# Tile 1's steps at lower expert numbers in a decode step with expert retrieval

**Trace summary.** How to read it: one execution, slowest core, us unless ns; L and a number is a source line. 1 busy time by engine, 2 the same in 40 slices (tenths; PEclk the granted TensorE clock), 3 DMA queues, 4 the chain that set the end, 5 groups by cost and what they waited for, 6 DMA issues and landing times.

```text
span 1724.0 us, 21666 instructions
## 1 busy us (share of the span) xinstructions
PE 1317.0 (76%) x7069; PEld 480.1 (28%) x7069; DVE 1165.6 (68%) x2798; ACT 807.1 (47%) x2337; POOL 645.7 (37%) x584
## 2 busy tenths in 40 slices
PE   9998978877878876778877777677777776677765
PEld 4454433333434421223222211111211111111110
DVE  2545657877666767677777777777766677667764
ACT  1424345865434445455555444455444445444443
POOL 0000234433444443444443444444444444444441
PEclk9999988887999978989898887878888878888866
DMA  9426699988999999999999999999999999999995
GB/s 354 162 98 247 233 363 393 419 352 308 419 420 421 420 373 401 422 401 420 421 420 420 421 421 422 421 421 422 421 420 422 421 404 422 422 421 421 421 421 233
DMA packets 99617, 657.88 MB, mean 382 GB/s; under 512 B 12640, under 2 KB 18144, under 8 KB 22944
## 3 DMA queue, kind: packets, MB, share of 16 engines
q0 software_dynamic: 83056, 604.28, 85.2%
q1 hardware_dynamic: 16448, 52.21, 8.0%
HBM read 653.24 MB, written 4.19 MB: 381 GB/s over the span
## 4 chain that ended last, share of the span: by engine, by line
DMA 42%; PE 28%; DVE 12%; ACT 9%; issue 6%; POOL 1%; SPq 0%; ACTq 0%; DVEq 0%; POOLq 0%
DMA R<-in_peer_uv,R 41%; PE ps L2085 11%; PE ps L1606 5%; DVE R L1526 5%; PE ps L1846 4%; ACT L935 2%; PE ps L1578 2%; POOL R L666 1%; ACT R L944 1%; ACT R L939 1%; ACT L843 1%; DMA R<-in_w_out 1%; DVE R L1313 1%; DVE R L1314 1%; DVE R L1316 1%
## 5 line engine op out<-in xcount | busy, mean ns | idle before, releaser
L2085 PE MATMUL ps<-R 64*64 64x512 f32 x4512 | 736.0, 733 | 360.1 <-ACT R L944 359.7
L666 POOL DMA_INDIRECT R<-in_peer_uv,R x564 | 630.1, 1117 | 856.1 <-PE ps L2085 782.7
L1526 DVE CUSTOM_DVE_ANT_0 R<-R 128x1024 f32<-128x1024 f32 x564 | 685.9, 1224 | 386.8 <-DMA R<-in_peer_uv,R 379.3
L935 ACT ACTIVATE R<-R 128x1 f32<-128x1 f32 x576 | 115.8, 201 | 605.6 <-DVE R L1526 604.8
L2085 PEld LDWEIGHTS ps<-R 64*64 64x64 f32 x4512 | 135.0, 150 | 710.9 <-ACT R L944 627.8
L944 ACT ACTIVATE R<-R 128x64 f32<-128x64 f32 x576 | 200.4, 348 | 54.3 <-ACT R L939 1.1
L1846 PE MATMUL ps<-A,R 128*128 128x256 f32 (+1 forms) x640 | 224.2, 475 | 0.0
L939 ACT ACTIVATE R<-R 128x1 f32<-128x1 f32 x576 | 169.7, 295 | 20.8
L1846 PEld LDWEIGHTS ps<-A,R 128*128 128x128 f32 (+1 forms) x640 | 96.1, 200 | 262.4 <-issue 259.5
L1606 PE MATMUL ps<-A,R 128*128 128x512 f32 (+1 forms) x256 | 102.1, 549 | 0.4 <-ACT R L717 0.4
L1578 PE MATMUL ps<-R 128*128 128x256 f32 (+2 forms) x352 | 78.4, 377 | 7.9 <-DMA R<-in_w_out 6.6
(11 more groups left out here) (302 smaller groups left out, 987.9 us busy)
## 6 DMA issues: line engine op xcount, KB each, us to landing
R<-in_peer_uv,R POOLq DMA_INDIRECT x564, 16.0
A<-in_w_pq SPq DMA_DIRECT2D x8, 1024.0 KB, 7.7
A<-in_w_in SPq DMA_DIRECT2D x3, 2048.0 KB, 20.3
R<-in_w_out SPq DMA_DIRECT2D x5, 1024.0 KB, 9.3
x_res<-in_x_prompt SPq DMA_DIRECT2D x6, 512.0 KB, 10.3
R<-in_w_out SPq DMA_DIRECT2D x1, 3072.0 KB, 9.8
R<-in_x_promptT SPq DMA_DIRECT2D x4, 512.0 KB, 7.5
R<-in_w_cq SPq DMA_DIRECT2D x2, 1024.0 KB, 10.5
```

Source lines behind the costliest of these rows:

```text
L666: pool.indirect_dma_start(slots[slot_of[g]], None, I["peer_uv"][:, :], bass.IndirectOffsetOnAxis(ap=idx[:, b % 4, k:k + 1], axis=0)).then_ ...
L935: act.activation(hgelu[:, b % 2, col], hdot[:, b % 2, col], ACT.Gelu).then_inc(gelu_ready, 1)
L1526: dve.tensor_tensor_reduce(u, u, xn(t), 1.0, 0.0, ALU.mult, ALU.add, hdot[:, b % 2, k:k + 1]).then_inc(u_used, 1)
L2085: ins = pe.matmul(bank(2 * (t % 2) + q)[rows], diag[tokens, g % DIAGS, :], v_rows[slot_of[g]][tokens, c * 512:(c + 1) * 512], start=first, ...
```

**Old kernel.**

- time, median of 3 runs: 1727.71 us (1723.27 to 1732.96)
- profiled execution: 1725.81 us, span 1724.0 us
- busy: PE / DVE / ACT / POOL: 76% / 68% / 47% / 37%
- DMA moved in all: 657.88 MB, mean 382 GB/s
- of it the gathers' queue: 604.28 MB, 85.2% of the 16 engines' span
- chain that ended last: DMA 42%, PE 28%, DVE 12%, ACT 9%, issue 6%

**Computes.**

```python
proj = xn @ w_in                                   # q, k, v, gu, gv
attn = sink_attention(rope(q), rope(k), v)         # window 128; the samples with cached keys
sgu = gelu(gu) * (tril(w_s) @ rms_norm(gelu(gv)) + b_s)
x = x + concat(rms_norm(attn), rms_norm(sgu)) @ w_out
x = x + softmax(q_c @ mem_k.T) @ mem_v @ w_co      # the samples with cached memory
# product-key mixer, 8 heads, top 16 each
s1, i1 = top_k(q1 @ keys1, 16); s2, i2 = top_k(q2 @ keys2, 16)
top, sel = top_k(s1[:, None] + s2[None, :], 16)
idx = i1 * 128 + i2 at sel; gate = softmax(top)
a = gelu(x @ u_tab[idx].T) * gate
y = x + a @ v_tab[idx]
```

**Change tried.** Tile 1's steps (`PREP_AT` to `OUT_AT`) and three phases of the ring move to expert numbers lower by three, some by two or four. Both halves of tile 1's output product (`out_one`) stand right around expert 1, and tile 4's gate product (`project(4, 2)`) behind them, in two parts and in another bank; `beside` is called after the other steps of an expert on TensorE. The transposes of tiles 3 and 4 move to higher expert numbers. Ahead of the loop, one step of tile 3's gate product stands before the wait for the cached values, and all of tile 4's key product before the wait for tile 0's rows. The cached memory values are laid out ahead of the launch so that one transfer with one run per partition brings them.

```diff
-SLOT_PHASES = ((0, (9, 8)), (4, (1, 2, 9, 8)), (8, (3, 4, 1, 2, 9)), (14, (3, 4, 1, 2, 9, 5)),
-               (18, (0, 9, 1, 2, 3, 4, 5)), (34, (0, 1, 2, 3, 4, 5, 7, 9)), (77, (0, 1, 2, 3, 4, 5, 7)), (140, (0, 1, 2, 3, 4, 5)), (225, (0, 1, 2, 3, 4, 5, 6)), (278, tuple(range(9))))
+SLOT_PHASES = ((0, (9, 8)), (3, (1, 2, 9, 8)), (6, (3, 4, 9, 1, 2)), (14, (3, 4, 9, 1, 2, 5)),
+               (18, (0, 9, 1, 2, 3, 4, 5)), (31, (0, 1, 2, 3, 4, 5, 7, 9)), (74, (0, 1, 2, 3, 4, 5, 7)), (140, (0, 1, 2, 3, 4, 5)), (225, (0, 1, 2, 3, 4, 5, 6)), (278, tuple(range(9))))
...
+    v = x["cache_mem_v"][0].reshape(SAMPLES, 2, P, NMEM)
+    t["mem_v"] = v.transpose(2, 0, 1, 3).reshape(P, SAMPLES * 2 * NMEM)
...
-        PREP_AT = {1: 4, 2: 125, 3: 200, 4: 210}
-        QUERY_AT = {1: 9, 2: 137, 3: 208, 4: 218}
-        CROSS_AT = {1: 12, 2: 141, 3: 222, 4: 244}
-        FFN_AT = {1: 31, 2: 161, 3: 268, 4: 16 * 23 + 2}
-        UNIT_AT = (27, 34, 41, 47, 54, 60)
-        OUT_AT = (80, 84, 88, 94, 98, 102, 108, 112, 116, 122, 126, 130)
-        LATE = {2: 9, 4: 8, 12: 10}
+        PREP_AT = {1: 1, 2: 122, 3: 200, 4: 210}
+        QUERY_AT = {1: 6, 2: 134, 3: 208, 4: 218}
+        CROSS_AT = {1: 9, 2: 138, 3: 222, 4: 244}
+        FFN_AT = {1: 28, 2: 158, 3: 268, 4: 16 * 23 + 2}
+        UNIT_AT = (24, 31, 38, 44, 51, 57)
+        OUT_AT = (77, 81, 85, 91, 95, 99, 105, 109, 113, 119, 123, 127)
+        LATE = {2: 9, 4: 8, 12: 7}
...
-            for b in range(SAMPLES):
-                load(vmem[:, b], I["cache_mem_v"][0, b].rearrange("(c p) h d -> p c (h d)", p=P), ld_mcache_v)
+            load(vmem, I["mem_v"].rearrange("p (b c k) -> p b c k", b=SAMPLES, c=2), ld_mcache_v)
...
@@ ScalarE, beside the loop @@
-                    if g == 1:
+                    if g == 0:
                         gates_out(3)
-                    if g == 3:
+                    if g == 4:
                         gates_out(4)
-                    if g == 4:
+                    if g == 8:
                         half_norm(3)
-                    if g == 6:
+                        half_norm(4)
+                    if g == 9:
                         qkT_evac(3)
-                    if g == 9:
-                        half_norm(4)
-                    if g == 10:
+                    if g == 11:
                         qkT_evac(4)
@@ VectorE, beside @@
                     attn_scaled(1, o_one)
+                    attn_take(1)
                 elif g == 1:
-                    attn_take(1)
-                elif g == 3:
                     gated(3)
-                elif g == 4:
                     add_one()
-                elif g == 5:
+                elif g == 7:
+                    gated(4)
+                elif g == 9:
                     half_rows(3)
-                elif g == 8:
-                    half_take(3)
-                    gated(4)
-                elif g == 10:
                     half_rows(4)
                 elif g == 12:
+                    half_take(3)
+                elif g == 13:
                     half_take(4)
@@ TensorE, ahead of the loop @@
+            project(3, 2, 0, 1)
             pe.wait_ge(l_pTo, 1)
-            pe.wait_ge(ld_mcache_v, 16 * SAMPLES)
+            pe.wait_ge(ld_mcache_v, 16)
...
-            project(3, 2, 0, 1)
+            project(3, 2, 1, 2)
...
             pe.wait_ge(h_T, 2)
-            project(4, 1, 0, 6)
+            project(4, 1)
             pe.wait_ge(xn_low, 1)
             sample_T(xn(0), f_tr, False)
-            project(4, 1, 6, KD)
...
-            project(3, 2, 1, 4)
+            project(3, 2, 2, 4)
@@ TensorE, beside @@
                 if g == 0:
                     attn_T(1, o_one, bank(3))
+                elif g == 1:
+                    out_one(0)
                 elif g == 2:
-                    out_one(0)
+                    out_one(1)
+                    pe.wait_ge(sgu_out, 4)
+                    project(4, 2, 0, 5)
                 elif g == 3:
-                    project(4, 2)
-                elif g == 4:
-                    out_one(1)
-                elif g == 5:
-                    pe.wait_ge(sgu_out, 4)
+                    project(4, 2, 5, KD)
+                elif g == 6:
                     pe.wait_ge(pq_so, 2)
+                    gating(4, bank(5))
+                elif g == 8:
+                    pe.wait_ge(p_T, 3)
+                    pe.wait_ge(sgu_out, TILES)
                     heads_T(3)
-                elif g == 7:
+                elif g == 10:
                     pe.wait_ge(qkT_out, 8)
-                    half_T(3)
-                    gating(4, bank(6))
-                elif g == 9:
-                    pe.wait_ge(sgu_out, TILES)
-                    pe.wait_ge(h_T, 3)
                     heads_T(4)
                 elif g == 11:
                     pe.wait_ge(qkT_out, 10)
+                    half_T(3)
+                elif g == 13:
                     half_T(4)
-                elif g == 13:
+                elif g == 14:
                     pe.wait_ge(h_T, 4)
                     pe.wait_ge(ld_sk, 80)
...
                     g = b * TOPK + k
-                    beside(g)
...
                         ffn(t, g - at)
+                    beside(g)
                     expert(b, k)
```

More of the change, by code:

```diff
@@ L431, in half_bank, with gates_bank, mixed_bank @@
             return 1 if t <= 2 else 5
+        def gates_bank(t):
+            return 6 if t == TILES - 1 else 2
+        def mixed_bank(t):
+            return 4 if t == 0 else 5 if t == TILES - 1 else 6
         def early_heads(s):
@@ L706, in gates_out @@
                 r = gate_rows(t)
-                act.activation(gu_rows(t)[r], bank(2)[r], ACT.Gelu, scale=rs_x[r, t:t + 1]).then_inc(gu_out, 1)
+                act.activation(gu_rows(t)[r], bank(gates_bank(t))[r], ACT.Gelu, scale=rs_x[r, t:t + 1]).then_inc(gu_out, 1)
             def values_out(t):
@@ L736, in qkT_evac @@
                     act.activation(kT_of(t), bank(5)[:, 0:P], ACT.Copy).then_inc(qkT_out, 1)
-                    act.activation(qT_of(t), v3(bank(6), 4), ACT.Copy).then_inc(qkT_out, 1)
+                    act.activation(qT_of(t), v3(bank(3), 4), ACT.Copy).then_inc(qkT_out, 1)
             def half_norm(t):
@@ L1126, in gated @@
                 mixed = tmp if t <= 2 else gv_rows(t)
-                chain(dve.tensor_tensor(v3(mixed, HEADS)[r], v3(bank(4 if t == 0 else 6)[r], HEADS),
+                chain(dve.tensor_tensor(v3(mixed, HEADS)[r], v3(bank(mixed_bank(t))[r], HEADS),
                                         bias[r].unsqueeze(2).broadcast_to([r.stop - r.start, HEADS, HD]), ALU.add))
@@ L1598, in project @@
                 n = NTH[t]
+                out_bank = bank(gates_bank(t) if c == 2 else c)
                 if first == 0:
@@ L1605, in project @@
                 for k in range(first, end):
-                    ins = pe.matmul(bank(c)[:, 0:CHUNKS[c][1] - CHUNKS[c][0]], tile_T(t)[:, k, :], w_in[c][:, k, :],
+                    ins = pe.matmul(out_bank[:, 0:CHUNKS[c][1] - CHUNKS[c][0]], tile_T(t)[:, k, :], w_in[c][:, k, :],
                                     start=(k == 0), stop=(k == KD - 1))
@@ L1630, in heads_T @@
                     w = width(t)
-                    out = bank(4 if t <= 2 else 6)[:, a * w:(a + 1) * w]
+                    out = bank(4 if t <= 2 else 3)[:, a * w:(a + 1) * w]
                     pe.transpose(out, q_rows(t)[r, a * P:(a + 1) * P], ident[r, r])
@@ L2122, in _ @@
                             scores(n)
-_INS = ['x_prompt', 'x_sample', 'mem_prompt', 'cache_swa_k', 'cache_swa_v', 'cache_mem_v', 'attn_sinks', 'g_sgu',
+_INS = ['x_prompt', 'x_sample', 'mem_prompt', 'cache_swa_k', 'cache_swa_v', 'attn_sinks', 'g_sgu',
         'w_co', 'g_ffn', 'g_final']
```

**Estimate beforehand.** The prediction took the core's 421 GB/s as the bound from about 430 us; 4 to 5 us before the first gather and 4 to 5 us at the ring's start made about 9 us off 1727.7: 1718.5 us, between 1708 and 1731.

**After the run.** Change in run time: -1.3%.

The changed kernel takes 1706.38 us (median of 4 runs, 1704.29 to 1707.65) against 1727.78 us for the kernel before, measured beside it: a ratio of 0.9874, 95% interval 0.9844 to 0.9904, or 21.4 us less. The forecast was 1718.5 us, 1708 to 1731.

The account below looks back on a forecast made before the run.

Parts of the forecast that it names:

- the gap around 390 us: Later gap, 390 to 410 us at 315 GB/s (5 us): moves with attention units and output pieces, loses as much as before.
- The road to the first dot product: Ahead of the first gather: one cached-values load and earlier steps of tile 4's key product, 4 to 5 us sooner.
- The single load of the cached values: Before the cached values' product: one piece with long runs replaces eight loads and lands three to four microseconds sooner.
- The start of the ring: First experts: output halves ahead of tile 4's gate product bring slots 1 to 4 sooner, 4 to 5 us back.
- Tile 1's output: Before tile 4's gate product: its second half, ending at 216.7 us before, ends about 11 us sooner.
- the stretch from 180 to 210 us: At the ring's start: 228 GB/s against 421, worth 13.8 us, of which a third, 4 to 5 us, comes back.
- The steady stretch: From about 430 us: the core moves 421 GB/s, its most; the change only brings the expert stream there sooner.
- nothing behind about 430 us is touched: From about 430 us on: the change alters nothing in that stretch, which runs at 421 GB/s.
- The slower ending: Transposes at experts 11 and 13 hold up sub-keys' load, slot 0 and gathers: near 1738 us; slower by over 0.5%: 0.09.

**Why the prediction had the direction right and the size wrong.**

**The main cause was left out.** The forecast said that the gap around 390 us hangs on the attention units and output pieces, that these move with their expert numbers, and that the gap would therefore lose as much as before. That step failed. The units moved by three experts, but the query steps of blocks 4 to 11 kept their numbers, so the two met differently (a unit is a piece of the prompt tiles' attention, a block 16 experts whose indices come out of one query product). Before, ScalarE stood still 5.68 and 5.16 us for the query product of blocks 5 and 6, since TensorE had just waited for VectorE in a unit and then ran slower (granted clock 0.50 from 360 to 365 us); in the changed kernel those waits are 0 and 0.94 us, one of 2.95 us came up at block 4, and the stretch from 350 to 430 us moved 395 instead of 323 GB/s. With the queries moved along by the same three experts the changed kernel took 1719.45 us instead of 1706.38, 13.1 us more, and the waits were back (4.67 and 4.66 us). With the queries alone moved three experts later, and no step of the change made, the kernel before took 1717.55 us instead of 1728.71, 11.2 us less. With the front of the change (what it does ahead of the loop and at the first experts), a ring slot given back sooner, and the units at old numbers, the same move of the queries took the time from 0.9980 to 0.9900 of the kernel before. So 11 to 14 of the 21 us come from the place of the queries against the steps that moved. In the traces of these three pairs 7 to 8.5 us of that lie between experts 40 and 84, where both stops are, and 3 to 4 us between experts 140 and 200, where tile 2's cross attention stands and a stop of 4 to 5 us at block 11's query product is gone too. That the lost time follows from ScalarE's stops is read from the traces, where the stops come and go with the place of the queries; no run moved the queries of one block alone.

**A second wait was overlooked.** The output weights' load sits in one queue behind the reload of tiles 3 and 4, and that waits for the last expert in slot 9 of the ring, which lies on their rows: expert 73 before, 67 after. TensorE's wait for these weights was 5.1 us before and is nothing after. With the front of the change alone, where the last user became expert 75, it was 12.4 us and the time 1730.26 us; giving the slot back at 67 took that to 1725.30 us. What the 5.1 us cost in the kernel before was not measured by itself. The forecast read the output pieces as moving unchanged and did not work out who uses the slot last.

**The lower numbers of units, output pieces and tile 2's steps seem to do a little.** With the queries placed alike, moving these steps takes the ratio from 0.9980 to 0.9950 in one pair of kernels and from 0.9900 to 0.9874 in the other: 4.5 to 5 us each time, less than the widths of the intervals together. In the traces about 2 us of it lie between experts 20 and 40, which take 51.6 to 52.0 us in the three kernels with the lower numbers and 53.6 to 54.2 us in the three with the same front and the old ones. TensorE's wait for VectorE at the units' transposes fell from 11.1 to 6.7 us in the changed kernel (300 to 450 us), but was 10.0 us when the queries were moved along, so that row does not explain both pairs; the cause of this part is open. With tile 2's cross attention, its feed-forward preparation and block 12's query put back, the stop at block 11's query product is back (4.92 us), and experts 140 to 200 take 157.6 us instead of 151.8 in the trace; but the kernel took 1708.16 us, only 1.8 us more, so how much of this stretch reaches the end is open too.

**The road to the first dot product: 4 to 5 us were forecast, about 3 came.** The single load of the cached values was to land 3 to 4 us sooner after its start, a figure that no row of the trace before showed; it took 8.57 us against 9.33 for the eight. The eight were handed in while the earlier ones already moved, so handing them in was not the cost it was taken for. In the pair of traces the first dot product of an expert starts 1.5 us sooner. One trace is not enough for this: in that of the changed kernel the load began 1.96 us later than before (144.00 against 142.04), in the five other kernels with the same code up to there it began at 141.42 to 142.52 us, and in all six the first dot product starts at 180.5 to 182.5 us. On average that is 181.6 us, against 184.4 in the two kernels with the old front, 2.8 us sooner. The term that was mis-sized is the load.

**The start of the ring: 4 to 5 us were forecast, and hardly anything lasted.** Tile 1's output did end 13 us sooner (11 were forecast), and the stretch from 180 to 210 us moved 265 instead of 228 GB/s. But the next one, 210 to 230 us, moved 288 instead of 378, and expert 20 began at 265.4 us against 265.0 before. Over the six traces with the new front expert 20 begins at 262.7 us, against 266.0 with the old one: 3.3 us sooner, of which 2.8 were there at the first expert. TensorE's work is the same, and the transposes of tiles 3 and 4 come later in exchange; which of the steps ate the lead was not tested. With the front alone the time was 1730.26 us, with the front and slot 9 given back sooner 0.9980 of before: the two together are worth about 3.5 us.

**What was right, and what not.** The steady stretch is bound by the gathers (421 GB/s before and 420 after, from 570 to 600 us), so a lead that is won ahead of it is kept: 19.5 us at expert 168, 18.7 at the last, and from expert 200 to the last all eight traces take 951 to 953 us. But the forecast also said that nothing behind about 430 us is touched. Output pieces and tile 2's steps that moved stand there, 600 to 680 us moved 385 GB/s before and 403 after, and the lead grew by 6 us between experts 144 and 168. The slower ending, with gathers held up behind the late transposes, did not come about in the sum.

**One rival that the traces rule out** is fewer switches of ScalarE's tables. The two costliest groups of table loads are 60 and 35 loads before and 61 and 34 after, and there are 140 in all both times, at a mean of 1283 ns. The Trainium skill, "ScalarE: Activation LUTs", section "What ACT_TABLE_LOAD costs", gives about 1283 ns for a load; the trace agrees.

**What to carry to other kernels.**

Where several streams of steps sit at fixed numbers beside one loop, moving one stream changes where it meets those that stay; look for each pair of meetings (here: a unit that makes TensorE wait for VectorE, and a copy that makes ScalarE wait for TensorE) and count the steps between them: three steps more took waits of 5.7 and 5.2 us to under 1 us here, and brought one of 2.95 us at another meeting. Read a lead of a few us from several traces, not from one pair: here the start of the first load differed by up to 2.6 us between traces of the same code. Before forecasting that a gap moves along, list what in it does not move. And when a ring's phases change, work out anew who uses each slot last, because a transfer queued behind that one user can hold up everything after it.

**What the runs showed of the hardware that was not expected.**

Eight transfers of 256 KB in short runs, handed in over 4.70 us, were all there 9.33 us after the first; one transfer of the same 2 MB with one run per partition took 8.57 us. In all traces the one took 8.15 to 8.57 us (six), the eight 9.33 and 9.79 (two); no run tells the number of transfers from the length of the runs.

A 1 MB load of output weights, issued right behind two loads of 512 KB and beside the gathers, landed 16.5 us after its issue before the change and 17.4 us with the front of the change alone, where other such loads in the same traces took 9.1 to 10.5 us. The Trainium skill, "DMA: Bandwidth & Descriptors", section "Queues, rings and completion order", states that each DMA engine takes turns between the queues that have work for it; a load that shares its own queue with a reload, and the engines with the gathers, would then be slow, and the trace agrees so far as these numbers go; no run here measured that load alone.
